# Sample products in two column tiles, another order of the sample tile, and other orders at stage heads and at the start

### What is the reference?

```python
h = rmsnorm(x, g_pre_mix)
z = h @ w_in                                  # 1024 -> 2048: [v | B | C | u]
ya = pool_mix(trailing_means(v) - v)          # four channel groups, windows 2, 4, 8, 16
yb = B * dwconv3_causal(C * u)
mix = concat(head_rmsnorm(ya), head_rmsnorm(yb)) @ w_out      # 1024 -> 1024
x = x + rmsnorm(mix, g_post_mix)
h = rmsnorm(x, g_pre_ffn)
up, new_ffn = dwconv3_causal(h @ w_up, ffn_buf, ffn_conv_w)   # 1024 -> 2 x 2816
f = (silu(up[..., :D_FF]) * up[..., D_FF:]) @ w_down          # 2816 -> 1024
x = x + rmsnorm(f, g_post_ffn)
```

### What was edited?

- Out and down products of tile 16 (64 rows, so 64 stationary columns) put their two halves into two column tiles of the array: half 0 at array column 0, half 1 at column 64. The results lie in one bank, partitions 0 to 63 and 64 to 127, in place of two banks at partitions 0 to 63. Squares and post norm of that tile take one instruction for each half, and GpSimd adds the two sums.
- In the last down products of a layer tile 16 comes second, not first.
- The order of z parts that layer 0 had (the first two chunks group by group, then chunk by chunk) holds in all layers, and the first two out products move from parts 7 and 8 to 9 and 10.
- At the head of up stage "a" the last mean squares, conv squares, a post norm and four pre-norms are issued at other places.
- At the start ScalarE's first function is called on a constant, the first weight loads are interleaved with the loads of the rows, and the norms of row tiles 6 to 14 come one part earlier.

The diff, without the lines in which `squares_post` does for its two halves what `post_norm` does:

```diff
...
-def parts_of(l):
...
-    if l:
-        return [(ci, j) for ci in range(6) for j in ZORDER]
-    return [(ci, j) for j in ZORDER for ci in (0, 1)] + [(ci, j) for ci in range(2, 6) for j in ZORDER]
...
-PARTS = [parts_of(l) for l in range(L)]
+ORDER = [(ci, j) for j in ZORDER for ci in (0, 1)] + [(ci, j) for ci in range(2, 6) for j in ZORDER]
+PARTS = [ORDER] * L
 PART_AT = [{cj: p for p, cj in enumerate(PARTS[l])} for l in range(L)]
...
-MIX_STEPS = [(12, 13, 14, 15, 16, 17, 18, 19, 20, 21, 22, 23)] + [(7, 8, 11, 12, 13, 15, 16, 17, 19, 20, 22, 23)] * 3
+MIX_STEPS = [(12, 13, 14, 15, 16, 17, 18, 19, 20, 21, 22, 23)] + [(9, 10, 11, 12, 13, 15, 16, 17, 19, 20, 22, 23)] * 3
 NMIX = 12
...
 UP_POSTS = {0: (11,), 2: (12,), 4: (13,), 6: (14,), 8: (15,), 10: (16,)}
-UP_NORMS = {0: (10,), 1: (11,), 2: (12,), 4: (13,), 6: (14,), 8: (15,), 10: (16,)}
+UP_NORMS = {0: (10,), 1: (11,), 3: (12,), 5: (13,), 7: (14,), 9: (15,), 11: (16,)}
...
-INIT_STEPS = {5: (6,), 6: (7,), 7: (8,), 8: (9,), 9: (10,), 10: (11,), 11: (12,), 12: (13, 14), 13: (15, 16)}
+INIT_STEPS = {4: (6,), 5: (7,), 6: (8,), 7: (9,), 8: (10,), 9: (11,), 10: (12,), 11: (13,), 12: (14,), 13: (15, 16)}
...
 DA_TILES = tuple(range(8))
-DB_TILES = (16,) + tuple(range(8, 16))
+DB_TILES = (8, 16) + tuple(range(9, 16))
 DB_PAIRS = (1, 2, 3, 1, 2, 0, 1, 2, 3)
...
+        def half_bank(k, hf):
...
+            return ps[64 * hf:64 * hf + 64, 2 * k * PBANK:2 * k * PBANK + 512]
...
+        def halfsum(p):
+            return b_cst[0:p, 194:195]
...
                         c0 = kt % 2 * D + hf * 512
-                        m = pe.i.matmul(bank(2 * k + hf, 0, 512, p), cat(kt, a, p), w.ap(c0, c0 + 512),
-                                        start=kt == 0, stop=kt == KT - 1)
+                        if t == 16:
+                            m = pe.i.matmul(half_bank(k, hf), cat(kt, a, p), w.ap(c0, c0 + 512),
+                                            start=kt == 0, stop=kt == KT - 1, tile_position=(0, 64 * hf))
+                        else:
+                            m = pe.i.matmul(bank(2 * k + hf, 0, 512, p), cat(kt, a, p), w.ap(c0, c0 + 512),
+                                            start=kt == 0, stop=kt == KT - 1)
                 m.then_inc(O_MM.h, O_MM.up(u))
...
                             c0 = kt % 2 * D + hf * 512
-                            m = pe.i.matmul(bank(2 * k + hf, 0, 512, p), src[kt].ap(a - base, a - base + p),
-                                            w.ap(c0, c0 + 512), start=kt == 0, stop=kt == NPAIR - 1)
+                            if t == 16:
+                                m = pe.i.matmul(half_bank(k, hf), src[kt].ap(a - base, a - base + p),
+                                                w.ap(c0, c0 + 512), start=kt == 0, stop=kt == NPAIR - 1,
+                                                tile_position=(0, 64 * hf))
+                            else:
+                                m = pe.i.matmul(bank(2 * k + hf, 0, 512, p), src[kt].ap(a - base, a - base + p),
+                                                w.ap(c0, c0 + 512), start=kt == 0, stop=kt == NPAIR - 1)
                     if give_back and ui < NPAIR // 2 - 1:
...
                         pool_mix(l, NPART - 1)
+                    if (i, t_, c) == (0, 1, 0):
+                        mean_squares(l, NPART - 1)
                 m.then_inc(U_MM.h, U_MM.up((l, "a", i, t_)))
...
                         turn_of += 1
-                        if i == 0 and t_ == 0:
-                            mean_squares(l, NPART - 1)
                     for u in up_tiles({k: (t,) for k, t in UP_STEPS.items()}, l, i):
...
+            act.wait_ge(D_INIT, 0)
+            act.i.activation(out=b_cst[:, 195:196], in_=epsv.ap(0, 1), func=AF.Square)
             for t in range(FIRST):
...
             act.wait_ge(VEC_IN, 0)
-            act.wait_ge(D_INIT, 0)
             for l in range(L):
...
                         squares_pre(u)
-                conv_squares(l, NPART - 1)
                 for i in range(NPAIR):
...
                     if i == 0:
+                        conv_squares(l, NPART - 1)
                         head_logs(l, NPART - 2)
...
                 tv = tmp[POST_AT[u] % 2].ap(0, D, p)
+                if u[2] == 16:
+                    for hf in range(2):
+                        lo, hi = 512 * hf, 512 * hf + 512
+                        m = dve.i.scalar_tensor_tensor(tmp[POST_AT[u] % 2].ap(lo, hi, p), half_bank(pairs_of[u], hf),
+                                                       ss(u, 3, p), gain["post"].ap(lo, hi, p), ALU.mult, ALU.mult)
+                    m.then_inc(D_POST.h, D_POST.up(u))
+                    return
                 dve.i.scalar_tensor_tensor(tv, pair(pairs_of[u], p), ss(u, 3, p), gain["post"].ap(0, D, p),
...
                 for i in range(NPAIR):
+                    for u in up_tiles(UP_POSTS, l, i):
+                        post_norm(u)
                     if i == 0:
...
                     for u in up_tiles(UP_POSTS, l, i):
-                        post_norm(u)
                         residual(u)
...
                 pool.wait_ge(A_SSQ, (u, which))
+                if u[2] == 16 and which == "post":
+                    pool.i.tensor_tensor(ss(u, c, p), ss(u, c, p), halfsum(p),
+                                         ALU.add).then_inc(P_EPS.h, P_EPS.up((u, "halves")))
+                    pool.wait_ge(P_EPS, (u, "halves"))
                 pool.i.tensor_tensor(ss(u, c + 1, p), ss(u, c, p), epsv.ap(0, 1, p),
...
             pool.wait_ge(X_IN[0], ("i", 0, 0))
-            weights(2)
+            weights(1)
             pool.wait_ge(D_INIT, 0)
-            for t in range(3):
-                root(("i", 0, t), "pre")
+            root(("i", 0, 0), "pre")
+            pool.wait_ge(X_IN[1], ("i", 0, 1))
+            weights(1)
+            root(("i", 0, 1), "pre")
+            root(("i", 0, 2), "pre")
             pool_history(0, 0)
...
                 root(("i", 0, t), "pre")
+            weights(2)
             pool_mix_in(0)
-            weights(6)
+            weights(4)
             for l in range(L):
...
             sp.i.dma_start(out=vec.ap(0, NV_L), in_=vec_d[:, 0:NV_L]).then_inc(VEC_IN.h, VEC_IN.up(0))
-            sp.wait_ge(W_IN[0], 0)
+            sp.wait_ge(X_IN[2], ("i", 0, 2))
             load_x(3)
```

More of the change, by code:

```diff
@@ L721, in squares_post @@
                     act.wait_ge(A_SSQ, (("i", 0, (14, 16)[POST_AT[u]]), "pre"))
+                if u[2] == 16:
+                    for hf in range(2):
+                        m = act.i.activation(out=tmpj[POST_AT[u] % 2].ap(512 * hf, 512 * hf + 512, p),
+                                             in_=half_bank(pairs_of[u], hf), func=AF.Square, scale=1.0 / 32,
+                                             accum_out=ss(u, 2, p) if hf else halfsum(p))
+                    m.then_inc(A_SSQ.h, A_SSQ.up((u, "post")))
+                    return
                 act.i.activation(out=tmpj[POST_AT[u] % 2].ap(0, D, p), in_=pair(pairs_of[u], p), func=AF.Square,
```

### What does the profiler show before the change?

How to read it: one execution, slowest core, us unless ns; L and a number is a source line. 1 busy time by engine, 2 the same in 40 slices (tenths; PEclk the granted TensorE clock), 3 DMA queues, 4 the chain that set the end, 5 groups by cost and what they waited for, 6 DMA issues and landing times.

```text
span 2756.3 us, 44705 instructions; the slowest of 8 cores (2750.9 to 2756.3 us)
## 1 busy us (share of the span) xinstructions
PE 2685.2 (97%) x14544; PEld 1423.9 (52%) x14544; DVE 1858.3 (67%) x1965; ACT 1322.0 (48%) x2186; POOL 1204.0 (44%) x1763
## 2 busy tenths in 40 slices
PE   6899999999999999999999999999999999999998
PEld 4554444664555444566455544456545544445653
DVE  5788764774588775577358877467636877746763
ACT  4665432552466543355256644345426664424542
POOL 5674432442467343344157644234416654414431
PEclk9999999999999999999999999999999999999999
DMA  8758856844735794774473678385446377839432
GB/s 195 134 154 188 169 100 144 148 72 99 161 103 130 173 168 94 153 127 71 118 163 92 140 168 163 89 174 101 70 132 135 115 165 154 147 88 173 73 58 82
DMA packets 221219, 356.95 MB, mean 130 GB/s; under 512 B 141568, under 2 KB 142720, under 8 KB 220992
## 3 DMA queue, kind: packets, MB, share of 16 engines
q0 software_dynamic: 45504, 164.12, 36.1%
q1 hardware_dynamic: 175488, 189.98, 25.0%
HBM read 415.79 MB, written 69.84 MB: 176 GB/s over the span
## 4 chain that ended last, share of the span: by engine, by line
PE 89%; DVE 4%; issue 2%; DMA 2%; ACT 1%; POOL 1%; DVEq 0%; POOLq 0%; ACTq 0%; SPq 0%
PE psum_all L662 24%; PE psum_all L624 23%; PE psum_all L643 22%; PE psum_all L559 12%; PE psum_all L601 7%; DMA sb_w<-wts 1%; DVE sb_r L952 1%; DVE sb_hs L890 1%; DVE sb_tp L898 1%; DVE sb_r L964 0%; DMA sb_h<-sb_hs 0%; DVE sb_x L907 0%; DVE sb_r L921 0%; DMA sb_x<-xp 0%; PE psum_all L580 0%
## 5 line engine op out<-in xcount | busy, mean ns | idle before, releaser
L1222 POOL TENSOR_TENSOR sb_r<-sb_r 128x1024 bf16<-128x1024 f32 (+1 forms) x176 | 429.0, 2437 | 655.0 <-DVE sb_r L996 392.2
L662 PE MATMUL psum_all<-sb_h,sb_w 128*128 128x370 bf16 x4224 | 662.6, 320 | 0.3 <-DVE sb_tp L898 0.3
L624 PE MATMUL psum_all<-sb_w,sb_r 128*128 128x512 bf16 (+1 forms) x2992 | 647.6, 379 | 0.0
L643 PE MATMUL psum_all<-sb_h,sb_w 128*128 128x512 bf16 x2816 | 618.0, 381 | 6.6 <-DVE sb_tp L898 6.6
L662 PEld LDWEIGHTS psum_all<-sb_h,sb_w 128*128 128x128 bf16 x4224 | 413.2, 98 | 249.4 <-issue 0.6
L559 PE MATMUL psum_all<-sb_h,sb_w 128*128 128x368 bf16 (+2 forms) x3072 | 499.6, 317 | 22.9 <-DVE sb_r L942 9.0
L624 PEld LDWEIGHTS psum_all<-sb_w,sb_r 128*128 128x128 bf16 (+1 forms) x2992 | 294.3, 99 | 351.9 <-issue 2.9
L643 PEld LDWEIGHTS psum_all<-sb_h,sb_w 128*128 128x128 bf16 x2816 | 275.9, 98 | 343.3 <-issue 17.4
L898 DVE SCALAR_TENSOR_TENSOR sb_tp<-psum_all,sb_ss,sb_g 128x1024 f32<-128x1024 f32 (+1 forms) x136 | 174.5, 1283 | 377.8 <-POOL sb_ss L1128 377.8
L559 PEld LDWEIGHTS psum_all<-sb_h,sb_w 128*128 128x128 bf16 x3072 | 300.8, 99 | 199.3 <-issue 31.7
L1125 POOL TENSOR_TENSOR sb_ss<-sb_ss,sb_cst 128x1 f32<-128x1 f32 (+1 forms) x289 | 60.0, 208 | 661.0 <-ACT sb_tp L736 395.3
(11 more groups left out here) (67 smaller groups left out, 2152.4 us busy)
## 6 DMA issues: line engine op xcount, KB each, us to landing
sb_w<-wts POOLq DMA_DIRECT2D x312, 512.0 KB, 8.6
res<-sb_x SPq DMA_DIRECT2D x112, 512.0 KB, 3.4
sb_x<-res SPq DMA_DIRECT2D x112, 512.0 KB, 4.5
sb_x<-xp SPq DMA_DIRECT2D x32, 512.0 KB, 6.2
sb_g<-gains SPq DMA_DIRECT2D x16, 512.0 KB, 7.5
yp<-sb_x SPq DMA_DIRECT2D x16, 512.0 KB, 2.9
sb_h<-sb_hs SPq DMA_TRANSPOSE x128, 3.1
res<-sb_x SPq DMA_DIRECT2D x7, 256.0 KB, 3.0
```

The source lines that it names most:

```text
L624: m = pe.i.matmul(bank(2 * k + hf, 0, 512, p), src[kt].ap(a - base, a - base + p), w.ap(c0, c0 + 512), start=kt == 0, stop=kt == NPAIR - 1)
L643: m = pe.i.matmul(bank(ua_pair[l, i, t_] * 2 + c, 0, 512), w.ap(c0, c0 + 128), hv[kt].ap(512 * c, 512 * c + 512), start=kt == 0, stop=kt = ...
L662: m = pe.i.matmul(bank(k, 0, 370), w.ap(c0, c0 + 128), hv[kt].ap(a - 2, a + 368), start=kt == 0, stop=kt == KT - 1)
L1222: pool.i.tensor_tensor(dst, b_r[:, g:g + n], b_r[:, v:v + n], ALU.mult).then_inc(P_GATE.h, P_GATE.up((l, blk, i)))
```

### How fast was the old version?

| | before |
|---|---|
| median of the runs | 2763.3 us |
| lowest run | 2758.37 us |
| the profiled execution | 2758.01 us |
| its span, slowest core (all cores) | 2756.3 us (2750.9 to 2756.3) |
| TensorE matmul, busy | 2685.2 us, 97% |
| VectorE / ScalarE / GpSimd, busy | 1858.3 (67%) / 1322.0 (48%) / 1204.0 (44%) us |
| chain that ended last, on TensorE | 89% |
| mean granted clock of TensorE | 0.993 to 0.995 |
| from 0 to 110 us | TensorE busy 79.05 us, DMA share 0.83, clock 0.95 |
| from 718.2 to 764.0 us (head of layer 1's z stage) | TensorE busy 41.47 us, DMA share 0.85 |
| from 764.0 to 895.0 us (the rest of it) | TensorE busy 130.01 us |
| from 467.0 to 632.5 us (an up stage "b") | TensorE busy 165.50 us |

### Did it help?

The edit saved 1.1% of the run time.

The changed kernel takes 2731.88 us in the median (2724.81 to 2995.67, 4 runs), the kernel before 2760.84 us (2756.14 to 3267.21, 4 runs). The ratio is 0.9885, with a 95% interval of 0.985 to 0.9921: 1.15% less time. Executions in which the cores of one die (four of the eight) ran at a lower clock, among them the longest of either kernel and, on cores 4 to 7, the profiled one of the last kernel in the table by stage, are left out of ratios and stage times. In the profiled execution one core was held up: on core 7 SyncE's issues of six turning DMAs, between 235 and 353 us, took 12.1 to 24.0 us each; VectorE waited 10.12 us for the longest of them, and TensorE 8.60 us behind VectorE. That core took 2736.1 us where the other seven took 2720.4 to 2725.6. What follows is read from core 3 (2725.1 us) unless a line says otherwise.

The account below looks back on a forecast made before the run. TensorE was taken to bound the kernel (89% of the span). Tile 16's column tiles 24 us, up head 6, z order 2 and start 3, together 35 us off 2763, gave 2728 us, between 2714 and 2752.

Parts of the forecast that it names:

- The column tiles: Tile 16's down and out products: two column tiles stream side by side, saving half of both, 26 us, counted as 24.
- The 2 us that the forecast took off: Tile 16's products: loading the stationary operand twice and changing the array's mode lower the saving from 26 to 24 us.
- The share of the out products: Tile 16's out product, 3.45 us: side-by-side halves save 1.73 us in each of four layers.
- The up stage's head: TensorE's 1.6 us wait in each layer behind a post norm goes as that moves ahead: 6 of 6.6 us.
- The order of the z parts: Head of a z stage: first weights asked for at half the pace, ending a 1.8 us wait; 2 us.
- The start: Row loads ahead of weights and a hidden table load shorten 20.3 us of waits for normed rows by 3 us.
- The strongest way to the other side: Column tiles run serially, each of 240 matmuls showing its 99 ns weight load: 24 us added, about 2776 us.

Follow-up runs that it names:

- the last kernel in the table by stage: The changed kernel with the head of the up stage put back as before; 2731.97 us in its lowest run, on a chip where the kernel before took 2762.04.

### Why was the prediction right, and which steps of it were not?

Forecast were 2728 us, between 2714 and 2752; measured were 2731.88, a gain of 29 us on 2760.84 where 35 were forecast. **The main cause of the gain is that the products of the 64 sample rows use two column tiles.** A down product of the sample tile takes 4.87 us where it took 9.61 in one column tile. With these products put back to one column tile, and all else kept, the kernel took 2747.5 us in its lowest run against 2724.8 (ratio to before 0.9962 in place of 0.9885): 22.7 of the 31 us between the lowest runs. That the total came near is partly luck: by stages the sample tile gave 23.1 us for 24, the head of the up stage 9.1 for 6, the start 1.3 for 3, and the z stages of layers 1 to 3 cost 3.5 us where 2 were to be gained.

**The column tiles, forecast at 24 us: right.** The forecast was that the two halves of each step stream side by side. They do: with the same tiles but first all of one half and then all of the other, the down product took 8.78 us, and alternating it takes 4.87, 0.111 us for each matmul against 0.218. In the stages these products gave 19.0 us in the down products and 4.1 us in the up stage. The Trainium skill, in "TensorE: Matmul & The Clock Gate", Part 3 on packing small matmuls, says that matmuls in different column tiles run at the same time and gives a speedup of 2.38 for three tiles. The trace agrees that they run together: two tiles give 9.61 / 4.87 = 1.97. The same part of the Trainium skill says that a weight load overlaps matmuls in flight only where the row group differs. Here both tiles use all rows, and 44 weight loads of 110 ns each lie within the same 4.87 us as the 44 matmuls, with TensorE never idle, so the two differ, and the measurement decides. The Trainium skill, in "TensorEngine Tiling (Array Packing)", Key Properties, says that a change of the tiling mode drains the array; the trace leaves little room for it, since half of 44 times 0.216 us is 4.75 and the product takes 4.87. The matmuls at either edge of the product start 0.31 us apart in place of 0.216, but they do so with one column tile too. The 2 us that the forecast took off for loading twice and for the change of mode were worked out from no row, and no run shows them: the down products gave the full 4 times 4.76 us that half a product was put at.

**The share of the out products was mis-sized.** I counted half of 3.45 us in four layers, 6.9 us. Put back, they cost 4.1 us. In the up stages the up products now wait up to 0.4 us in each layer for VectorE's older taps (line 1010), 1.4 us in all, and once 0.4 us for the sample tile's own post norm (line 919). The list of before does not have these two waits, and they are gone again with the products put back. They are 1.8 of the missing 2.8 us; the rest stays open. The missing 2.8 us and the 2 us taken off for nothing nearly cancel, which is why 24 came out as 23.1.

**The up stage's head, forecast at 6 us: the amount was too low and the step failed.** The step was that TensorE would no longer stand 1.6 us behind the post norm. It still does, for 1.66 us in layers 0 to 2. The post norm is early on VectorE's list, but its root stood on GpSimd behind the issue of the next layer's pool mix load, which waits for the last pool mix product. With that issue put behind the root the wait went, the stage took 1.5 to 1.6 us less in each of these three layers, and the kernel 2720.8 us in its lowest run against 2724.8. What the reordering did bring came from other places: the 0.5 us wait for squares is gone in each layer, the post norm's wait is gone in layer 3, and the clock no longer falls. Before, two waits in a row (0.5 and 1.64 us with one short matmul between) were followed by a granted clock of 0.63 for 4.6 us, a mix of the 1.2 and 2.4 GHz levels, in 23 of 32 cases, at 1.7 us each; after the single wait of 1.66 us it stayed at 1.00 in all. The up stages got 13.2 us shorter, and still 9.1 us with the sample tile's products put back. With the old head put back, four cores showed up stages 4.3 us longer, with 6 falls of the clock in 16 cases; without a fall the old head costs 2.6 us.

**The order of the z parts, forecast at 2 us: failed.** The forecast was that a slower call for weights at the head of a z stage ends the wait of 1.8 us for them. That wait did vanish, on all cores (it was 1.8 us on one core only, and nothing to 5.1 us on the others). But it lay on the way to a later one. The fourth product of the second part needs the bank that the first part's conv gate gives back 11 us after the stage's first product, in either order; TensorE now spends the whole way in one wait of 2.67 us. The wait for the conv gate rose from 9.0 to 13.0 us. The z stages of layers 1 to 3 got 3.5 us longer, some 2 us of it by the clock, which fell there in 21 of 24 cases against 11 of 24 before, at 1.7 us each. With the old order put back the lowest run was 2724.5 us against 2724.8: no gain from the new order. By an estimate from the stage times of seven kernels, with the falls of the clock taken off, the new order costs about 1 us.

**The start, forecast at 3 us: not confirmed.** The forecast was that row loads ahead of weights and a hidden table load shorten the 20.3 us of waits for normed rows. The first z product starts at 20.1 us in both kernels (median of the cores), and these waits are 21.2 us in place of 20.3. The z stage of layer 0 is 1.3 us shorter in the median, while the cores of one kernel differ by several us. A wait for a turned row tile, 3.7 us on core 1 before and up to 3.1 us on the others, is at most 0.2 us now; a wait of up to 1.9 us for the pool mix weights, whose load the change puts behind more weight loads, is new on five cores. That the earlier norms ended the first and the later load made the second is only argued; no run took the start apart.

**The strongest way to the other side** was that the column tiles run one after the other, each with its weight load in full. It did not come: the product takes half its time, and TensorE shows no idle time in it.

### What carries over to other kernels?

In this kernel a product with 64 stationary columns in one column tile cost as much as one with 128 (9.61 and 9.50 us for 44 matmuls). Where a product has to be done in two halves anyway, put the halves into two column tiles and alternate them: 1.97 times as fast here, with no other engine's time changed by more than 3 us in all. Before a wait is booked as a gain, look for what ends next: the wait for weights in front of a later-ending wait was worth nothing, and a post norm moved ahead was still held by its root, behind a load's issue on GpSimd. When idle stretches of TensorE stand close together, read the granted clock behind them too, since it can cost as much as the wait.

### What was not expected of the hardware?

A fall of the clock after the same idle stretch is not certain. After 2.65 to 2.68 us of idle at the head of layer 1's z stage, the windows showed clocks of 0.78 and 0.74 over the next 6.7 us on one core of the changed kernel, and 1.00 on a core of the kernel with the pool mix load later. With the parts in one order and the same wait of about 2.67 us, the long stage was seen in 21, 23, 7 and 3 of 24 cases in four kernels and in 8 of 12 in a fifth; what decides it is open.

The matmuls of two column tiles do not have to be neighbours in the program to overlap. With all matmuls of one half first and then all of the other, four pairs and not one started within 30 ns of each other where the halves meet, in every down product of the run, and the product took 8.78 us in place of 9.61.
